# Expert weights of two routed layers: one load per matrix with 8 KB pieces, or two loads with 4 KB pieces

## The chip, the cores and the metric

The kernel runs on one core of a Trainium2 chip. The metric is device microseconds for one execution, median of several runs. Before the change it is 3028.47 us (three runs, 3026.65 to 3029.53).

## The reference, cut to what matters

Two transformer-like blocks follow each other on 1024 tokens of width 1024. Each ends in a routed layer of experts; only these two layers are touched. The first has 16 experts, the second 32, and each token goes to two of them:

```
h = silu(x @ w_gate[e]) * (x @ w_up[e])     # 1024 -> 256
y = (h @ w_down[e]) * weight of the token   # 256 -> 1024
out[token] += y
```

Every expert has three matrices of float32: gate and up are 1024 x 256, down is 256 x 1024, so each is 1 MB (1,048,576 bytes). The rest of each block (attention, convolutions, a recurrent branch, projections) is the same before and after.

## The kernel before, in words

`run_experts` (L1501) does one routed layer, and is called twice: with the name moe1_run for the first block and moe2_run for the second; in the trace both show as moe_run. Router logits are turned into a list of blocks. A block is up to 128 token slots of one expert. The profiled execution worked through 24 blocks in the first layer and 34 in the second.

The loop handles two blocks per pass, p = 0 and p = 1, and each p has its own buffers: `raw[p][j]` for the three matrices as loaded (j = 0 gate, 1 up, 2 down), `hi_up`, `lo_up`, `hi_dn`, `lo_dn` for the two float32r parts into which each matrix is split, `x[p]` for the tokens of the block and `y[p]` for its result. So a raw buffer is filled for block b + 2 once block b has been split. What each engine does for a block, in the order written in the code:

- **SP** issues the loads of the weights (`load`, L1597 and L1598). In the loop it reads the expert's number into a register, and for each j it waits until DVE has made the low part from the buffer (`s_lo[j]`), then issues one transfer. In memory a matrix is laid out so that each of the 128 partitions takes 8 KB in one piece.
- **ACT** rounds each raw matrix to the high part (`round_up`, L1798, and `round_down`, L1805, whose instructions are at L1802 and L1809), after waiting for the load on `s_raw[p][j]`. Each transfer adds 16 to that semaphore, so the wait is for 16 * i + 16 in pass i. ACT also copies turned tokens out of PSUM (L1816), applies silu (L1823), rounds the middle (L1827), and writes the weighted result y (L1834).
- **DVE** subtracts to get the low parts (L1967), which frees the raw buffer, and makes the low parts of the tokens and the middle.
- **PE** turns the tokens (L1723), multiplies them with gate and up in three products per pair of parts (L1739), turns the middle (L1749) and multiplies it with down (L134).
- **POOL** issues the row transfers: it gathers the tokens of block b + 4 (L1647; a row is 4 KB) and scatters the result of block b with an addition into memory (L1657). Scatters may hit the same rows, so each waits until the previous one has landed.

Before the loop, the six matrices of the first two blocks are loaded while DVE still computes the routing. After the loop of SP the last scatters are awaited (L1621).

Of the kernel before, what the change touches and what calls it, by code (L numbers as in the profile page):

```python
# [1500 lines left out]
def run_experts(nc, cst, name, experts, logits, w1, w3, w2, v_d, h_d):  # L1501
# [17 lines left out]
    with stage(nc, name) as st:  # L1519
        shape = [[P, KD, HID], [P, KD, HID], [P, KH, D]]  # L1520
        raw = [[st.sb(f"w{j}_{p}", shape[j]) for j in range(3)] for p in range(2)]
# [49 lines left out]
        s_raw = [[st.sem(f"w{j}_loaded{p}") for j in range(3)] for p in range(2)]  # L1571
# [17 lines left out]
        def more(eng):  # L1589
            return eng.value_load(passes[0:1, 0:1], min_val=E // 2 - 1, max_val=NB // 2 - 1)  # L1590

        with nc.Block() as block:
            @block.sync
            def _(sp):
                ws = [w.rearrange("e (p c) n -> p e c n", p=P) for w in (w1, w3, w2)]

                def load(p, j, e):  # L1597
                    sp.dma_start(raw[p][j][:], ws[j][:, e].rearrange("p a c n -> p (a c) n")).then_inc(s_raw[p][j], 16)  # L1598

                def expert_of(i, p):  # L1600
                    return bass.ds(sp.value_load(expert[0:1, bass.ds(2 * i + p, 1)], min_val=0, max_val=E - 1), 1)

                for p in range(2):
                    for j in range(3):
                        load(p, j, slice(p * (E - 1), p * (E - 1) + 1))
                sp.wait_ge(s_list, 1)
                for p in range(2):
                    e = expert_of(1, p)
                    for j in range(3):
                        sp.wait_ge(s_lo[j], p + 1)  # L1610
                        load(p, j, e)
                n = more(sp)
                with sp.Fori(1, n) as i:
                    for p in range(2):
                        e = expert_of(i + 1, p)
                        for j in range(3):
                            sp.wait_ge(s_lo[j], 2 * i + p + 1)
                            load(p, j, e)
                for p in range(2):
                    sp.wait_ge(s_st[p], 16 * n + 16)  # L1620
                sp.sem_inc(s_go, 1)  # L1621
# [172 lines left out]
            @block.scalar  # L1794
            def _(act):
                act.sem_inc(s_y, Y0)

                def round_up(i, p, j, first=False):  # L1798
                    act.wait_ge(s_raw[p][j], 16 * i + 16)
                    if not first:  # L1800
                        act.wait_ge(s_up, 2 * i + p - 1)
                    act.copy(hi[p][j], raw[p][j][:]).then_inc(s_hi[j], 1)  # L1802

                def round_down(i, p, first=False):
                    b = 2 * i + p  # L1805
                    act.wait_ge(s_raw[p][2], 16 * i + 16)
                    if not first:
                        act.wait_ge(s_down, b - 1 + DOWN0)
                    act.copy(hi[p][2], raw[p][2][:]).then_inc(s_hi[2], 1)  # L1809

                def round_rows(i, p, first=False):
                    b = 2 * i + p
                    if not first:
                        act.wait_ge(s_up, b - 1)
                    act.wait_ge(s_turn, b + 1)
                    act.copy(xT[p][0][:].rearrange("p c t -> p (c t)"), turn[:]).then_inc(s_xh, 1)  # L1816

                def gate(i, p, first=False):
                    b = 2 * i + p
                    act.wait_ge(s_up, b + 1)  # L1820
                    if not first:
                        act.wait_ge(s_he, b)
                    act.activation(sil[:], up[p][:, 0:HID], ACT.Silu).then_inc(s_sil, 1)  # L1823

                def round_middle(i, p):
                    act.wait_ge(s_hturn, 2 * i + p + 1)
                    act.copy(hT[0][:].rearrange("p c t -> p (c t)"), hturn[:, 0:HID]).then_inc(s_hh, 1)  # L1827

                def copy_results(i, p, first=False):
                    b = 2 * i + p  # L1830
                    if not first:
                        act.wait_ge(s_st[p], 16 * i)
                    act.wait_ge(s_down, b + 1 + DOWN0)
                    act.mul(y[p][:], down[:], place_w[:, bass.ds(b, 1)]).then_inc(s_y, 1)  # L1834

                for p in range(2):
                    for j in range(2):
                        round_up(0, p, j, True)
                    if p == 0:
                        round_down(0, 0, True)  # L1840
                act.wait_ge(s_diff, 1)
                act.activation(gx[:], gx[:], ACT.Exp).then_inc(s_exp, 1)
                act.activation(ex[:], ex[:], ACT.Exp).then_inc(s_exp, 1)
                round_rows(0, 0, True)
                round_rows(0, 1, True)
                gate(0, 0, True)
                act.wait_ge(s_list, 1)
                n = more(act)

                def one_pass(i, first=False):  # L1850
                    for p in range(2):
                        nxt = (i + p, 1 - p)
                        round_up(i + 1, p, 0)
                        round_middle(i, p)
                        round_rows(i + 1, p)
                        round_up(i + 1, p, 1)
                        gate(*nxt)
                        round_down(*nxt)
                        copy_results(i, p, first)

                act.wait_ge(s_weights, 1)
                one_pass(0, True)
                with act.Fori(1, n) as i:
                    one_pass(i)
                round_down(n, 1)
                round_middle(n, 0)
                gate(n, 1)
                copy_results(n, 0)
                round_middle(n, 1)
                copy_results(n, 1)  # L1870
# [819 lines left out]
```

## Time and profile before

| | |
|---|---|
| time, median of three runs | 3028.47 us |
| profiled execution | 3029.62 us, span of its instructions 3027.9 us, mean granted clock 0.947 |
| busy share over the span | PE 89%, DVE 49%, ACT 36%, POOL 29% |
| weight loads | 174 transfers of 1024 KB (72 in the first layer, 102 in the second) |
| hardware queue of SP | 195496 packets, 340.84 MB, 33.5% of 16 engines' span |
| software queue of POOL | 17280 packets, 33.60 MB, 4.5% |

How to read it: times are microseconds from the start of the span unless marked ns. The busy shares are means over stages with different limits, so the two expert layers are read by themselves. They lie at about 1020 to 1320 us and 2603 to 3028 us. Section 2 of the page cuts the span into 40 slices of 75.7 us; the mean share of the 16 DMA engines shows as 9 tenths in the slices that lie wholly inside these two layers (6 in the very last one), and as 5 tenths or fewer in all the others. An instruction's bracket tells how long its engine stood idle before it and what ended that.

### The profile page before, as it was taken

How to read it: one execution, taken by the hardware profiler on the slowest of the kernel's cores; microseconds unless marked ns; L12 is line 12 of the kernel's file. 1: busy time of each engine (PE TensorE's matmuls, PEld its weight loads, DVE VectorE, ACT ScalarE, POOL GpSimd, SP SyncE). 2: the span in 40 equal slices, each digit the busy share in tenths (PEclk: the TensorE clock that was granted, in tenths of full speed). 3: DMA queues.
4: the chain of work that ended last, by engine and by line, in shares of the span. 5: the costliest groups of instructions: out<-in, count | busy, mean ns of one | idle time of the engine just before them, and what ended most of it. 6: DMA issues, size and time to landing. Idle time of an engine off the chain costs nothing. (4 is left out here: it accounts for less than half of the span.)

```text
span 3027.9 us, 33907 instructions
## 1 busy us (share of the span) xinstructions
PE 2707.8 (89%) x12054; PEld 1990.5 (66%) x12054; DVE 1485.7 (49%) x1816; ACT 1095.9 (36%) x1437; POOL 868.6 (29%) x686
## 2 busy tenths in 40 slices
PE   4999897999999799849999799997999989798987
PEld 3899454767768677737555455555778768676775
DVE  4196342222123578752366544443424543577776
ACT  3012342000012277750233344431331332277775
POOL 1242422212122134512100232322333322145554
PEclk7999898999999799969999899998999999799999
DMA  3120112111114499952422232322112114499996
GB/s 93 30 56 15 41 35 60 35 48 48 35 35 168 165 341 357 350 169 82 176 63 63 73 83 58 83 64 75 41 42 55 48 49 162 154 333 338 316 320 203
DMA packets 212868, 375.64 MB, mean 124 GB/s; under 512 B 40760, under 2 KB 159880, under 8 KB 189992
## 3 DMA queue, kind: packets, MB, share of 16 engines
q1 hardware_dynamic: 195496, 340.84, 33.5%
q0 software_dynamic: 17280, 33.60, 4.5%
q8 instruction: 54, 0.88, 0.1%
q14 instruction: 38, 0.31, 0.0%
HBM read 326.80 MB, written 72.48 MB: 132 GB/s over the span
## 5 line engine op out<-in xcount | busy, mean ns | idle before, releaser
L1967 DVE TENSOR_TENSOR moe_run_w_low_up<-moe_run_w,moe_run_w_high_up 128x2048 fp32r<-128x2048 f32 x116 | 265.6, 2291 | 128.7 <-ACT moe_run_w_high_up L1802 126.3
L1802 ACT CAST moe_run_w_high_up<-moe_run_w 128x2048 fp32r<-128x2048 f32 x116 | 221.3, 1908 | 135.2 <-DMA moe_run_w<-w_gate 52.8
L1739 PE MATMUL moe_run_up<-moe_run_w_high_up,moe_run_xT_high 128*128 128x512 f32 x464 | 194.3, 419 | 37.0 <-issue 36.9
L134 PE MATMUL rnn_ps<-uT_again_high,rnn_w_high 128*128 128x512 f32 x512 | 201.2, 393 | 0.0
L134 PE MATMUL rnn_ps<-uT_again_low,rnn_w_high 128*128 128x512 f32 x512 | 199.4, 390 | 0.0
L134 PE MATMUL rnn_ps<-uT_again_high,rnn_w_low 128*128 128x512 f32 x512 | 199.2, 389 | 0.0
L1739 PE MATMUL moe_run_up<-moe_run_w_high_up,moe_run_xT_low 128*128 128x512 f32 x464 | 185.3, 399 | 0.0
L1739 PE MATMUL moe_run_up<-moe_run_w_low_up,moe_run_xT_high 128*128 128x512 f32 x464 | 185.3, 399 | 0.0
L1294 DVE TENSOR_TENSOR merge_gated<-merge_branch,merge_gate 128x512 f32<-128x512 f32 x48 | 33.2, 692 | 302.2 <-ACT merge_gate L1279 302.2
L134 PE MATMUL merge_gates<-uT_high,merge_wg_high 128*128 128x512 f32 x384 | 170.1, 443 | 0.0
L1140 ACT ACTIVATE mla_probs<-mla_scores 128x512 f32<-128x512 f32 x192 | 94.1, 490 | 196.1 <-PE mla_scores L1072 140.2
L1279 ACT ACTIVATE merge_gate<-merge_gates 128x512 f32<-128x512 f32 x48 | 28.8, 600 | 352.3 <-PE merge_branch L122 352.3
L1085 PE MATMUL mla_out<-mla_probs,mla_v 128*65 128x512 f32 (+3 forms) x384 | 154.6, 499 | 0.0
L1168 DVE TENSOR_REDUCE mla_piece_max<-mla_max 128x1 f32<-128x512 f32 (+1 forms) x192 | 100.4, 553 | 108.4 <-PE mla_max L1047 71.2
L134 PE MATMUL merge_gates<-uT_low,merge_wg_high 128*128 128x512 f32 x384 | 152.1, 396 | 0.0
L134 PE MATMUL merge_gates<-uT_high,merge_wg_low 128*128 128x512 f32 x384 | 150.9, 393 | 0.0
L122 PE MATMUL mla_scores<-mla_q_hi,mla_k_hi 97*128 97x512 f32 x192 | 120.2, 626 | 21.4 <-DMA mla_q_hi<-mla_neg_rows 21.4
L1647 POOL DMA_INDIRECT moe_run_x<-v,moe_run_rows x58 | 123.0, 2121 | 50.0 <-POOL moe_run_rows L1683 27.6
L1739 PEld LDWEIGHTS moe_run_up<-moe_run_w_high_up,moe_run_xT_high 128*128 128x128 f32 x464 | 88.8, 191 | 73.5 <-issue 56.8
L1967 DVE TENSOR_TENSOR moe_run_w_low_down<-moe_run_w,moe_run_w_high_down 128x2048 fp32r<-128x2048 f32 x58 | 132.4, 2282 | 0.0
L146 POOL CAST rnn_w_high<-rnn_raw 128x1024 fp32r<-128x1024 f32 x32 | 40.1, 1252 | 289.9 <-PE rnn_ps L134 243.1
L122 PE MATMUL merge_branch<-features,merge_wy 128*128 128x512 f32 x256 | 117.6, 592 | 0.0
(489 smaller groups left out, 6840.8 us busy)
## 6 DMA issues: line engine op xcount, KB each, us to landing
moe_run_w<-exp_w SPq DMA_DIRECT2D x72, 1024.0 KB, 9.3
moe_run_w<-w_gate SPq DMA_DIRECT2D x34, 1024.0 KB, 9.6
moe_run_w<-w_up SPq DMA_DIRECT2D x34, 1024.0 KB
moe_run_w<-w_down SPq DMA_DIRECT2D x34, 1024.0 KB
rnn_raw<-w_in SPq DMA_DIRECT2D x32, 512.0 KB, 3.9
merge_raw<-w_in SPq DMA_DIRECT2D x24, 512.0 KB, 3.9
out_h<-x SPq DMA_DIRECT2D x16, 512.0 KB, 4.6
v<-out_v SPq DMA_DIRECT2D x16, 512.0 KB, 2.9
```

Of the source, the lines that this page charges most:

```text
L122: last = pe.matmul(out, lhsT, rhs, start=(n == 0), stop=(n == len(pairs) - 1))
L134: last = pe.matmul(out, a, b, start=(k == 0), stop=(k == n - 1))
L146: own(eng.tensor_copy(high, raw))
L1085: pe.matmul(ps_o[n][0:DH + 1, first - a:b - a], v_aug[h % 2][0:rows, t, :], probs[g % R_P][0:rows, first - a:b - a], start=(t == 0), stop= ...
L1140: act.activation(probs[g % R_P][0:rows, first - a:b - a], ps_s[g % R_S][0:rows, first - a:b - a], ACT.Exp).then_inc(s_exp, 1)
L1168: dve.tensor_reduce(pm[:, i, n:n + 1], ps_m[g % R_M][:, 0:b - a], AX.X, ALU.max).then_inc(s_mxfree, 1)
L1279: act.activation(sg[u % NB][:], ps_g[u % NB][:], ACT.Sigmoid).then_inc(s_sg, 1)
L1294: dve.tensor_tensor(pr[b][:], ps_y[b][:], sg[b][:], ALU.mult).then_inc(s_done, 1)
L1647: pool.indirect_dma_start(out=x[p][:], out_offset=None, in_=v_d, in_offset=bass.IndirectOffsetOnAxis(ap=rows[p][:, 1:2], axis=0), bounds_c ...
L1739: last = pe.matmul(up[p][:], a, w, start=(h == 0 and k == 0), stop=(h == 1 and k == 3 * HK - 1))
L1802: act.copy(hi[p][j], raw[p][j][:]).then_inc(s_hi[j], 1)
L1967: dve.tensor_tensor(lo[p][j], raw[p][j][:], hi[p][j].bitcast(F32), ALU.subtract).then_inc(s_lo[j], 1)
```

## The change

Each weight matrix is loaded by two transfers: the first brings the first half of every partition's 8 KB, the second the other half. Each adds 16 to the same semaphore, so that the full matrix is there at 32 per pass, and ACT's two waits count accordingly. For gate and up the half is 4 of the 8 rows that a partition holds, for down 1 of 2. The buffers, the order of the loads and all else stay.

```diff
@@ run_experts, SP @@
                 def load(p, j, e):
-                    sp.dma_start(raw[p][j][:], ws[j][:, e].rearrange("p a c n -> p (a c) n")).then_inc(s_raw[p][j], 16)
+                    w, c = ws[j][:, e].rearrange("p a c n -> p (a c) n"), shape[j][1] // 2
+                    sp.dma_start(raw[p][j][:, 0:c], w[:, 0:c]).then_inc(s_raw[p][j], 16)
+                    sp.dma_start(raw[p][j][:, c:], w[:, c:]).then_inc(s_raw[p][j], 16)
@@ run_experts, ACT @@
                 def round_up(i, p, j, first=False):
-                    act.wait_ge(s_raw[p][j], 16 * i + 16)
+                    act.wait_ge(s_raw[p][j], 32 * i + 32)
...
                 def round_down(i, p, first=False):
                     b = 2 * i + p
-                    act.wait_ge(s_raw[p][2], 16 * i + 16)
+                    act.wait_ge(s_raw[p][2], 32 * i + 32)
```

## Rows read from the trace of the kernel before

**Rows 1.** Busy time by stretch: engines' us (count), granted clock, DMA share, GB/s.
```profile
1130.00:1180.00 50.00, 45.40 (x208) 35.29 (x208) 41.35 (x30) 38.74 (x33) 21.57 (x15) 1.00 1.01 360
...
2670.00:2740.00 70.00, 63.44 (x299) 50.10 (x298) 54.84 (x39) 53.24 (x46) 31.71 (x19) 1.00 0.95 341
...
2880.00:2950.00 70.00, 62.74 (x287) 49.52 (x286) 53.28 (x37) 49.60 (x44) 38.00 (x19) 0.98 0.91 320
```

**Rows 2.** Timeline of SP's issues, second layer: start, us, line, transfer.
```profile
2779.88 0.33 SPq L1598 DMA_DIRECT2D moe_run_w<-w_down  x1
2781.12 0.33 SPq L1598 DMA_DIRECT2D moe_run_w<-w_gate  x1
2781.55 0.56 SPq L1598 DMA_DIRECT2D moe_run_w<-w_up  x1
2791.24 0.33 SPq L1598 DMA_DIRECT2D moe_run_w<-w_down  x1
...
2802.81 0.33 SPq L1598 DMA_DIRECT2D moe_run_w<-w_down  x1
```

**Rows 3.** Timeline of ACT and DVE around the same block.
```profile
2788.32 1.11 ACT L1834 ACTIVATE moe_run_y<-moe_run_down,moe_run_place_weights 128x1024 f32<-128x1024 f32 x1
...
2791.48 1.90 ACT L1802 CAST moe_run_w_high_up<-moe_run_w 128x2048 fp32r<-128x2048 f32 x1 [2.05 <-DMA moe_run_w<-w_gate]
...
2796.02 1.91 ACT L1802 CAST moe_run_w_high_up<-moe_run_w 128x2048 fp32r<-128x2048 f32 x1 [1.44 <-DMA moe_run_w<-w_up]
...
2797.96 2.29 DVE L1967 TENSOR_TENSOR moe_run_w_low_up<-moe_run_w,moe_run_w_high_up 128x2048 fp32r<-128x2048 f32 x1 [0.78 <-ACT moe_run_w_high_up L1802]
...
2800.50 2.28 DVE L1967 TENSOR_TENSOR moe_run_w_low_down<-moe_run_w,moe_run_w_high_down 128x2048 fp32r<-128x2048 f32 x1
```

**Rows 4.** Waits of ACT, 2590 to 3028 us: us in total, times, longest.
```profile
ACT moe_run_w_high_up L1802 <- DMA moe_run_w<-w_gate: 52.8, 31, 9.0
ACT moe_run_w_high_up L1802 <- DMA moe_run_w<-w_up: 29.5, 25, 2.1
```

**Rows 5.** Chain that ended last, in order of time: start, us, what.
```profile
2785.09 10.12 DMA out<-moe_run_y,moe_run_rows
...
3006.95 6.05 DMA out<-moe_run_y,moe_run_rows
...
3013.89 4.81 DMA out<-moe_run_y,moe_run_rows
```

**Rows 6.** Timeline of POOL: scatters that bound the counts, one inside, the last.
```profile
1084.07 1.60 POOL L1657 DMA_INDIRECT h<-moe_run_y,moe_run_rows  x1 [6.39 <-PE moe_run_turn L1723]
...
1292.82 1.61 POOL L1657 DMA_INDIRECT h<-moe_run_y,moe_run_rows  x1 [3.60 <-DMA h<-moe_run_y,moe_run_rows]
...
2669.94 1.60 POOL L1657 DMA_INDIRECT out<-moe_run_y,moe_run_rows  x1 [5.51 <-DMA out<-moe_run_y,moe_run_rows]
...
2796.10 1.61 POOL L1657 DMA_INDIRECT out<-moe_run_y,moe_run_rows  x1 [3.96 <-DMA out<-moe_run_y,moe_run_rows]
...
2988.24 1.60 POOL L1657 DMA_INDIRECT out<-moe_run_y,moe_run_rows  x1 [3.57 <-DMA out<-moe_run_y,moe_run_rows]
...
3019.55 1.57 POOL L1657 DMA_INDIRECT out<-moe_run_y,moe_run_rows  x1 [3.87 <-DMA out<-moe_run_y,moe_run_rows]
```

**Rows 7.** Stretches with loads alone: two of 8 KB, two of 4 KB pieces.
```profile
1025.00:1033.00 8.00, 1.22 (x4) 0.93 (x4) 6.67 (x28) 5.69 (x3) 0.00 (x0) 0.50 1.01 427
...
2605.00:2617.00 12.00, 2.07 (x4) 1.17 (x4) 10.14 (x29) 6.96 (x4) 2.36 (x6) 0.50 1.01 424
...
1327.00:1330.00 3.00, 0.00 (x0) 0.00 (x0) 1.01 (x1) 0.39 (x1) 0.00 (x0) 0.50 1.03 416
...
910.00:912.00 2.00, 2.00 (x10) 1.65 (x9) 0.00 (x0) 0.00 (x0) 0.00 (x0) 1.00 0.99 395
```

**Rows 8.** Timeline of ACT: the last two results of the second layer.
```profile
3010.48 1.11 ACT L1834 ACTIVATE moe_run_y<-moe_run_down,moe_run_place_weights 128x1024 f32<-128x1024 f32 x1 [2.51 <-PE moe_run_down L134]
...
3015.59 1.11 ACT L1834 ACTIVATE moe_run_y<-moe_run_down,moe_run_place_weights 128x1024 f32<-128x1024 f32 x1 [3.73 <-PE moe_run_down L134]
```

## The prediction

> **What bounds the kernel now.** I read the busy shares by stretch first, inside the two expert stages alone, since only they are touched. In both, the 16 DMA engines are the fullest resource: their share is 1.01 in a stretch inside the first stage, 0.95 and 0.91 in two of the second, while PE, DVE and ACT show gaps [rows 1]. Next, the issues of SP in the second stage: per block of 128 slots three loads of 1 MB go out almost together, the down matrix when DVE has finished with its buffer, gate and up 1.2 to 1.7 us later, and then SP waits some 10 us for the next free buffer [rows 2]. Third, the engines that consume them: ACT's rounding of a gate matrix waits 2.05 us for the load, that of an up matrix 1.44 us [rows 3], and over the stage this is 52.8 us in 31 waits and 29.5 us in 25 [rows 4]. So the weights come late in nearly every block. From the up load's landing to the next burst of issues the path is ACT's cast at 2796.02 (1.91 us), DVE's low part (2.29 us) and DVE's low part of the down matrix, which ends at 2802.78; SP issues at 2802.81 [rows 2, 3]. That is 6.8 us. The up matrix landing at 2796.02 had been issued at 2781.55, and by the time it lands the next burst (2791.24 and just after) is 4.8 us old: there is always a load queued behind the one that is awaited, so the loop is paced by how fast the DMA engines get through their queue, not by the latency of one transfer.
>
> A second chain looks just as binding. The chain of waits that ended last runs from scatter to scatter: POOL issues each only when the one before has landed, about 10.1 us under weight traffic, but 6.05 and 4.81 us at the end, when no weights are loaded [rows 5]. Issue to issue it is (1292.82 - 1084.07) / 19 = 10.99 us in the first stage and (2988.24 - 2669.94) / 28 = 11.37 us in the second [rows 6]. Yet the result of the scatter at 2796.10 was ready at 2788.32 + 1.11 = 2789.43 and waited 6.7 us [rows 3, 6]; nothing that makes results waits for the scatter (its y buffer is needed again two blocks, some 22 us, later). So I take the scatter chain as a queue behind the production of results, and the weights on the DMA engines as the pace.
>
> **The change part by part.** *Bytes.* None are added or removed; 3 x 1.049 MB = 3.146 MB of weights per block stay.
>
> *Pieces.* 8 KB per partition becomes 4 KB: 256 pieces per matrix instead of 128, hence 24 more per DMA engine and block. Their price I take from stretches where the engines did nothing else. Weight loads of 8 KB pieces ran at 427 GB/s over 8 us and 424 over 12 us at share 1.01; loads with 4 KB pieces ran at 416 GB/s over 3 us at share 1.03, and at 395 at share 0.99 [rows 7]. A block's weights cost 3.146 MB / 427 to 424 = 7.37 to 7.42 us before; at 416 they cost 7.56 us, at 395 7.96 us. So the price per block lies between 0 (if the 4 KB stretches only lost time between transfers) and 0.59 us; I take 7.56 less the mean 7.40 = 0.16 us, from the 416 row, because it is the one as fully busy as the rows of 8 KB. Below 0 I exclude for the transfer itself: over 2 us or more no stretch of 4 KB pieces that I read is faster than those of 8 KB. The Trainium skill ("DMA: Bandwidth & Descriptors", section "Why small descriptors are slow") gives a fixed overhead of about 3 cycles a packet; at its 850 MHz that is an estimate of 24 x 3.5 ns = 0.085 us a block, or 4.6 us over 54 blocks, in the same direction as the rows and smaller.
>
> *Where it is paid.* The first two blocks' weights of each stage load while DVE routes tokens, so there it costs nothing: if that cover were gone, six matrices would cost 0.3 us. The first stage has 24 blocks (72 loads), the second 34, so 22 + 32 = 54 blocks pay: 54 x 0.16 = 8.6 us. In the second stage the mean share leaves 5 to 9% of the engines idle, but the casts wait there as well, so I charge it in full; both ends (0 or all of 32 x 0.16 = 5.1 us) stay in the range.
>
> *Issues.* Three more per block on SP, 0.33 to 0.56 us each [rows 2], so the last piece of a burst goes out about 1.3 us later. It hides behind the 4.8 us for which the queue is still busy at a burst. Nothing but these loads stands in SP's stream in the loop. Uncovered it would cost 54 x 1.3 = 70 us.
>
> *Waits.* ACT's count goes from 16 to 32 per matrix, one wait as before; both halves must have landed, and the second is the end of the same bytes. Behind it on ACT stand the gate, the middle's cast and y, as before. Cost 0.
>
> *Sharing with gathers and scatters.* POOL's row transfers run beside the weights. A scatter in traffic takes 10.12 us against 4.81 to 6.05 without [rows 5], so about 4 to 5 us of it are weight pieces ahead of or between its own rows. With half as long pieces I estimate half of that, 2 us, less per scatter. Since results wait for it only at the end, this is worth little: the last result was ready at 3015.59 + 1.11 = 3016.70 and its scatter went out at 3019.55, after the one before had landed [rows 6, 8]. That one waited from 3011.59 to 3013.89; sent 0.9 us after its result it would start at 3012.5, so the end moves by -1.4 us. I take this; the bounds are 0 and the 2.85 us that the last result waits.
>
> **Sum.** 8.6 - 1.4 = +7.2 us on the profiled execution of 3029.62 us (span 3027.9 us and 1.7 us around it), which gives 3036.8 us. That execution lies 1.15 us above the median of the runs, so against the median of 3028.47 us I forecast 3036 us, +0.25%. The late link stays the same: ACT waiting for gate and up.
>
> **The rivals.**
> 1. *Hidden in the second stage.* Its DMA share is only 0.91 to 0.95 [rows 1], so the longer pieces may fall into idle time and only the first stage's 22 x 0.16 = 3.5 us stay; with the -1.4 us, 3028.5 + 2.1 = 3030.6 us. Against it: the queue behind the awaited load is never empty there. A lower price per piece ends in the same place.
> 2. *The scatter chain is the pace (faster).* If, against my reading, results are held back by scatters, each scatter 2 us shorter speeds the loop until the DMA engines are full. The second stage could fall by its idle 5 to 9%, about 7% of 28 x 11.37 = 318 us, 22 us; the first, at 1.01, has nothing to give; less the 8.6 us for the pieces: -13 us, 3015 us. It decides as soon as a producer waits for a landing. For: it is the chain that ended last, and the share is below 1. Against: results wait 6.7 us for it, and ACT waits for weights, not for scatters. The Trainium skill ("DMA: Bandwidth & Descriptors", section "Queues, rings and completion order") says that an engine takes turns between queues packet by packet; by that rule smaller weight packets hand bandwidth to scatters. The 10.12 against 4.81 us agree with such sharing.
> 3. *Weights yield (slower still).* What the scatter gains the weights lose while it runs, 1 to 2 us a block. If the queue then runs dry before the next burst, part is lost for good; at 0.5 us a block in all the time is 3028.5 + 27 = 3055 us. The 4.8 us of queue at a burst speak against it.
> 4. *A fixed cost per transfer.* The Trainium skill ("DMA: Bandwidth & Descriptors", section "Rules for kernel authors") asks for 1 MB or more per transfer, and the fit in its section "Anatomy of one DMA", 2 us plus bytes / 436 GB/s, would as an estimate add 6 us to a block. Here three transfers a block with 4.4 us each by that fit would not fit into 11.37 us beside gathers and scatters, so transfers overlap and the rule does not bind. What the rows can price of it is the exposed issue time, 1.3 us a block: 3028.5 + 70 = 3099 us.
>
> **How the numbers follow.** Forecast (+4 to +16 us) 0.45; rival 1 0.30; rival 2 0.15; rival 3 0.07; rival 4 0.03. The measurement tells 0.2%, 6 us, from no change. Of the forecast's own spread 0.07 falls under 6 us. Faster: rival 2 and a little of rival 1, 0.17. Same: 0.28 + 0.07 = 0.35. Slower: 0.38 + 0.10 = 0.48. For the range I leave out 0.1 at either end: from 3012 us, which takes in rival 2 to a little beyond its middle, to 3047 us, which takes in 0.34 us a block; the forecast's own range is 3032 to 3044 us.
>
> **What would show it.** Right: in full stretches of the stages the DMA share at or above before with GB/s slightly lower; scatters landing in about 8 us; results waiting less than 6.7 us for their scatter; ACT still waiting for gate and up; blocks 0.1 to 0.3 us longer. Wrong: blocks shorter than 10.99 and 11.37 us (rival 2), or casts waiting longer with a lower DMA share (rivals 3 and 4).

## The result, and the profile after

The changed kernel takes 3063.39 us (median of four runs, 3054.36 to 3066.53) against 3028.9 us (four runs, 3026.65 to 3029.53): ratio 1.011, 95% interval 1.0087 to 1.0133. That is 34.5 us, 0.64 us for each of the 54 blocks that pay, where I had forecast 0.16 us and 3036 us in all, and it lies outside my range. The profiled execution of after took 3054.36 us (span 3052.6, 24.7 us longer than before), the shortest of the four; readings of its trace account for 24.7 us, not for all of the 34.5. Lines of the code have moved by two (ACT's casts are L1804, y is L1836, the scatter L1659).

Three lines of the page after: the hardware queue (packets, MB, share), and the chain that ended last, by engine and by line.

```profile
q1 hardware_dynamic: 220552, 340.85, 34.3%
...
PE 11%; issue 1%; DVE 1%; DMA 0%; POOL 0%; ACT 0%; POOLq 0%; DVEq 0%; ACTq 0%
PE moe_run_up L1741 6%; PE moe_run_down L134 3%; PE moe_run_turn L1725 1%; PE moe_run_hturn L1751 0%; DMA out<-moe_run_y,moe_run_rows 0%; DMA moe_run_x<-v,moe_run_token 0%; PE moe_run_hturn L1769 0%; POOL out L1659 0%; PE moe_run_down L1707
```

The bytes are the same, the packets 25056 more. Scatters, the "DMA out" of the last line, are at 0% of the chain; of the chain before, DMA was 11%:

```profile
DMA 11%; issue 1%; PE 1%; DVE 1%; POOL 0%; POOLq 0%; ACT 0%; DVEq 0%
```

Next, the windows of after that answer to [rows 1] and [rows 7], with a long one in each stage; columns as there.

```profile
1130.00:1180.00 50.00, 44.29 (x203) 34.15 (x202) 38.37 (x27) 34.53 (x30) 17.42 (x14) 1.00 1.02 344
2670.00:2740.00 70.00, 62.23 (x285) 49.04 (x283) 52.15 (x37) 50.20 (x43) 23.84 (x18) 0.98 0.96 328
2880.00:2950.00 70.00, 61.70 (x286) 47.94 (x285) 53.53 (x39) 49.88 (x44) 25.18 (x18) 1.00 0.91 305
...
1100.00:1280.00 180.00, 161.04 (x727) 126.93 (x726) 132.80 (x95) 128.58 (x112) 62.97 (x48) 0.96 0.99 335
2690.00:2970.00 280.00, 244.63 (x1097) 191.62 (x1098) 203.89 (x145) 194.19 (x168) 95.20 (x71) 0.96 0.93 316
1029.00:1037.00 8.00, 1.23 (x4) 0.93 (x4) 6.59 (x30) 5.69 (x3) 0.00 (x0) 0.50 1.02 378
2621.00:2633.00 12.00, 2.07 (x4) 1.17 (x4) 10.13 (x31) 6.91 (x4) 1.13 (x2) 0.50 1.01 377
```

The same two long windows of the kernel before:

```profile
1100.00:1280.00 180.00, 164.69 (x768) 130.81 (x767) 140.94 (x100) 135.90 (x117) 86.57 (x48) 0.99 0.99 357
2690.00:2970.00 280.00, 249.67 (x1151) 196.58 (x1150) 214.35 (x151) 204.80 (x175) 145.09 (x75) 0.99 0.92 326
```

Read the last two columns together. The engines are as busy as before (0.99 and 0.93 against 0.99 and 0.92), and move less: 335 against 357 GB/s, 316 against 326. The clearest rows are the two of loads alone: at a full share 378 and 377 GB/s, where 8 KB pieces ran at 427 and 424 [rows 7]. No scatter, gather or wait of the loop is in them.

ACT's, DVE's and POOL's waits from 2605 us to the end of after (columns as in [rows 4]):

```profile
POOL out L1659 <- ACT moe_run_y L1836: 112.2, 16, 10.0
DVE moe_run_w_low_up L1969 <- ACT moe_run_w_high_up L1804: 94.2, 39, 5.8
POOL out L1659 <- DMA out<-moe_run_y,moe_run_rows: 75.2, 15, 7.5
ACT moe_run_w_high_up L1804 <- DMA moe_run_w<-w_gate: 74.3, 28, 9.6
...
ACT moe_run_w_high_up L1804 <- DMA moe_run_w<-w_up: 4.2, 4, 2.3
```

and of the kernel before, from 2590 to 3028 us, those two that [rows 4] does not show:

```profile
POOL out L1657 <- DMA out<-moe_run_y,moe_run_rows: 148.0, 32, 7.8
DVE moe_run_w_low_up L1967 <- ACT moe_run_w_high_up L1802: 80.7, 56, 3.4
```

ACT waits for gate and up as long as before in sum (78.5 against 82.3 us), now nearly all of it for gate; the loss shows one link on, where DVE waits 13.5 us more for ACT's part. POOL waited 148.0 us for earlier scatters and now 75.2; it waits for results instead. The timeline of POOL after, inside and at the end, beside the last result on ACT:

```profile
2791.07 1.61 POOL L1659 DMA_INDIRECT out<-moe_run_y,moe_run_rows  x1 [9.53 <-ACT moe_run_y L1836]
...
3044.30 1.57 POOL L1659 DMA_INDIRECT out<-moe_run_y,moe_run_rows  x1 [3.62 <-DMA out<-moe_run_y,moe_run_rows]
```

```profile
3041.89 1.11 ACT L1836 ACTIVATE moe_run_y<-moe_run_down,moe_run_place_weights 128x1024 f32<-128x1024 f32 x1 [3.73 <-PE moe_run_down L134]
```

The last result waits 3044.30 - 3043.00 = 1.3 us for its scatter, before 2.85. Over all scatters the time from a result to its scatter has a median of 1.0 and 1.1 us in the two stages, before 4.9 and 6.6. From scatter to scatter, over the same 19 and 28 intervals as in [rows 6],

```profile
1087.55 1.60 POOL L1659 DMA_INDIRECT h<-moe_run_y,moe_run_rows  x1 [5.41 <-DMA h<-moe_run_y,moe_run_rows]
...
1308.70 1.61 POOL L1659 DMA_INDIRECT h<-moe_run_y,moe_run_rows  x1 [6.48 <-DMA h<-moe_run_y,moe_run_rows]
...
2683.68 1.60 POOL L1659 DMA_INDIRECT out<-moe_run_y,moe_run_rows  x1 [4.44 <-ACT moe_run_y L1836]
...
3012.30 3.55 POOL L1659 DMA_INDIRECT out<-moe_run_y,moe_run_rows  x1 [7.27 <-DMA out<-moe_run_y,moe_run_rows]
```

it is 11.64 and 11.74 us, against 10.99 and 11.37: (0.65 x 19) + (0.37 x 28) = 22.7 of the 24.7 us.

### The profile page after: what moved, and what is told of

The parts are those of the page before. It is cut to its first block and busy times, and to the rows that moved or that the text cites. A ratio compares the mean times of both kernels' runs of the same rounds, so it can differ in the third digit from the quotient of the medians.

```text
span 3052.6 us, 34324 instructions
## 1 busy us (share of the span) xinstructions
PE 2723.0 (89%) x12054; PEld 2003.0 (66%) x12054; DVE 1483.4 (49%) x1816; ACT 1093.8 (36%) x1437; POOL 797.9 (26%) x686
## 5 line engine op out<-in xcount | busy, mean ns | idle before, releaser
L1804 ACT CAST moe_run_w_high_up<-moe_run_w 128x2048 fp32r<-128x2048 f32 x116 | 221.3, 1908 | 135.3 <-DMA moe_run_w<-w_gate 74.3
L134 PE MATMUL moe_run_down<-moe_run_w_high_down,moe_run_hT_high 128*128 128x512 f32 x232 | 100.8, 435 | 55.3 <-issue 51.5
```

The lines of the kernel that those rows point to most:

```text
L134: last = pe.matmul(out, a, b, start=(k == 0), stop=(k == n - 1))
```

## The experiments

Three causes were open after the result. **H**: the two halves are read at different times, so each load reads 4 KB and leaves out 4 KB, the "holes", and the memory or the engines are slower for it. **N**: each further load costs. **P**: the shorter piece costs, only more than I had priced. Times of all runs are against the kernel before, run beside them (medians 3028.7 to 3030.0 us); ratios have 95% intervals. Runs that bring other weights or leave scatters out also work through 24 and 34 blocks.

### Pieces, loads and holes one at a time

*Two loads, 4 KB pieces, no holes*: each load is one unbroken half of a matrix; which features lie in which partition changes, and the token and middle turns follow.

```diff
-ws = [w.rearrange("e (p c) n -> p e c n", p=P) for w in (w1, w3, w2)]
+ws = [w.rearrange("e (h p c) n -> p e h c n", p=P, h=2) for w in (w1, w3, w2)]
...
-sp.dma_start(raw[p][j][:, 0:c], w[:, 0:c]).then_inc(s_raw[p][j], 16)
-sp.dma_start(raw[p][j][:, c:], w[:, c:]).then_inc(s_raw[p][j], 16)
+sp.dma_start(raw[p][j][:, 0:c], w[:, 0]).then_inc(s_raw[p][j], 16)
+sp.dma_start(raw[p][j][:, c:], w[:, 1]).then_inc(s_raw[p][j], 16)
```

> Two loads per matrix with 4 KB pieces as in the change, but the matrix is cut so that each load reads one unbroken half of it (512 KB); the order in which the tokens' features meet the weights' rows is changed to fit. Count of loads, of pieces and of waits is as in the changed kernel; only the 4 KB holes between the pieces of a load are gone. Theory H (the holes: all engines read every second 4 KB at a time, and that is slower): the loads before the loop go at 415 GB/s or more instead of 377 to 381, and the time is 3030 to 3040 us. Theory N (twice as many loads): 3055 to 3066 us, 380 GB/s. Theory P (short pieces as such): 3055 to 3066 us, 380 GB/s.

Measured 3033.98 us, ratio 1.0027 (1.0012 to 1.0041).

*One load, 4 KB pieces, one from each half of the matrix* (the same layout):

```diff
+sp.dma_start(raw[p][j][:].rearrange("p (h c) n -> p h (c n)", h=2), w).then_inc(s_raw[p][j], 16)
```

> One load per matrix, as before the change, but with 4 KB pieces: a partition takes one piece from each half of the matrix. Theory N (twice as many loads): as before, 3025 to 3035 us, 420 GB/s in the loads before the loop. Theory P (short pieces): 3055 to 3066 us, 380 GB/s. Theory H (holes): each engine alternates between two unbroken halves, so no holes: 3030 to 3045 us.

Measured 3042.21 us, ratio 1.0036 (1.0017 to 1.0055).

*Two loads with pieces of 7 KB and 1 KB*, 8 KB apart as in the change:

```diff
-w, c = ws[j][:, e].rearrange("p a c n -> p (a c) n"), shape[j][1] // 2
+w = ws[j][:, e].rearrange("p a c n -> p (a c n)")
+r, c = raw[p][j][:].rearrange("p c n -> p (c n)"), 7 * HID
```

> Two loads per matrix as in the change, but cut 7 KB and 1 KB of each partition's 8 KB instead of 4 and 4. Theory N (twice as many loads): 3055 to 3066 us, 380 GB/s before the loop. Theory P (short pieces): most bytes travel in 7 KB pieces, 3030 to 3045 us. Theory H (holes): a first load reads 7 of 8 KB and has hardly a hole, a second reads 1 KB of each 8: 3030 to 3050 us.

Measured 3050.53 us, ratio 1.0077 (1.0057 to 1.0096).

*One load in memory order, cut into 4 KB pieces* by a gap of 64 bytes in the buffer:

```diff
-raw = [[st.sb(f"w{j}_{p}", shape[j]) for j in range(3)] for p in range(2)]
+raw = [[st.sb(f"w{j}_{p}", [P, 2, KH * BANK + 16])[:, :, 0:KH * BANK] for j in range(3)] for p in range(2)]
```

> One load per matrix, read in the order of memory as before, but its buffer has a gap of 64 bytes in the middle of each partition's 8 KB, so the pieces are 4 KB and 256 per load. Theory H (holes) and theory N (twice as many loads): 3028 to 3040 us, 415 GB/s or more before the loop; the price of the pieces alone is 24 x 5 ns a block, 7 us. Theory P (short pieces): 3055 to 3066 us, 380 GB/s.

Measured 3043.36 us, ratio 1.0051 (1.0035 to 1.0067).

Together: without holes 4 KB pieces cost 0.27 to 0.51%, and two loads (0.27%) no more than one (0.36 and 0.51%). So N falls, and P has in whole times about the size that I had given it, or up to twice that: 8 to 15 us, 0.15 to 0.29 us a block. In windows of 8 and 12 us of the loads ahead of the loops, these three runs read 398 to 416 GB/s, the change 378 and 377. What is left of the change's 1.1%, 18 to 26 us, needs the holes or something that comes with them. The single load with the gap came out 3 us above the range of H and N. The uneven halves, 21 us slower than before, hit no range: 0.5 us above that of H, 5 below those of N, 6 above that of P, so they decide nothing.

### The loads by themselves

SP loads the six matrices of the first two blocks (6.29 MB) again and again before each layer, while no other loads run (the routing on DVE falls beside the first set), and awaits each set.

```diff
+def timed(pieces):
+    for eng, dst, src in pieces:
+        eng.dma_start(dst, src).then_inc(s_try, 16)
+    ...
+    sp.wait_ge(s_try, seen)
```

> The kernel before, with trial loads added ahead of each expert stage, while nothing else runs: the same six matrices (6.29 MB) are loaded in seven ways, each way waited for before the next, and all seven twice: (1) whole, 8 KB pieces; (2) halves as in the change, 4 KB pieces with 4 KB holes; (3) halves that are each unbroken in memory, 4 KB pieces; (4) quarters with 2 KB pieces and 6 KB holes; (5) quarters unbroken in memory; (6) the six first halves with holes, then the six second halves; (7) the first halves twice, read alone (also 6.29 MB); (8) first and second halves by turns from matrix to matrix. Theory H (holes): 1 takes about 15.5 us, 3 under 16.3, 2 about 17.5, 4 longer than 2, 5 close to 3 but for its pieces; 6 and 7 at least as long as 2. Theory N (count of loads): 2 = 3 = 6 = 7 = 8, about 17.5 us, 4 = 5, about 21 us. Theory P (short pieces): the same pairs equal.

The windows are cut from the first packet to the last of a set, in the order whole, halves with holes, unbroken halves, quarters with holes, unbroken quarters:

```profile
1018.77:1034.71 15.94, 2.24 (x9) 1.95 (x9) 13.44 (x46) 0.00 (x0) 3.21 (x11) 0.50 0.98 395
1036.14:1054.61 18.47, 1.80 (x10) 1.58 (x10) 1.03 (x6) 0.00 (x0) 0.00 (x0) 0.50 0.90 341
1056.03:1073.04 17.01, 0.00 (x0) 0.00 (x0) 0.00 (x0) 0.00 (x0) 0.00 (x0) 0.50 0.93 370
1074.46:1094.05 19.59, 0.00 (x0) 0.00 (x0) 0.00 (x0) 0.00 (x0) 0.00 (x0) 0.50 0.92 321
1095.49:1113.76 18.27, 0.00 (x0) 0.00 (x0) 0.00 (x0) 0.00 (x0) 0.00 (x0) 0.50 0.96 345
```

Means of the four such sets of this one execution: 15.99, 17.77, 16.84, 19.33 and 18.05 us. First halves of all six and then the second halves take 18.71 us, first and second by turns from matrix to matrix 17.94, and the first halves twice 18.71, so reading the same bytes again is no faster. N and P alone do not explain it, since loads of the same count and piece differ (17.77 and 16.84, 19.33 and 18.05): something that comes with the holes slows the loads with nothing beside them. But unbroken pieces cost more than H had expected (16.84 us, where it had less than 16.3).

*How far apart.* The same, with 4 or 8 KB pieces whose starts lie a given distance apart, and at the end first halves from SP and second halves from ACT at once.

```diff
+TRIALS = [(4, 4), (4, 8), (4, 12), (4, 16), (4, 20), (4, 8.5), (8, 8), (8, 16), (8, 24)]   # KB, KB apart
...
+src = flat[at:at + P * s].rearrange("(p m) -> p m", m=s)[:, 0:n]
```

> Loads of 6.29 MB measured alone before each routed layer, pieces of 4 or 8 KB per partition whose starts lie a given distance apart in memory, each distance twice, one after the other; the trial loads add time to the run as a whole. At the end first halves are issued from SP and second halves from ACT at the same time. Theory A (what is slow is starts at even multiples of 4 KB, since the 16 DMA engines work in step and then ask only for part of the memory): 4 KB pieces 8 and 16 KB apart take 18.5 us or more, 4 KB pieces 4, 8.5, 12 and 20 KB apart about 16.8 us; the 8 KB pieces 16 KB apart are slower than the unbroken ones (16.0 us), those 24 KB apart not. Theory B (any hole between neighbouring pieces hurts, wherever it is): all 4 KB distances but 4 KB take 17.8 us or more alike, and 8 KB pieces with holes take over 16.5 us, 16 and 24 KB apart alike. Both halves at once from two queues: near 16.8 us if neighbouring halves need only be read at about the same time, near 18 us if the order within one queue is what counts.

One set each, in that order, then the two queues at once:

```profile
1022.05:1038.48 16.43, 2.73 (x11) 2.44 (x12) 13.93 (x46) 0.00 (x0) 3.21 (x11) 0.50 0.99 383
1039.95:1058.82 18.87, 1.27 (x8) 1.05 (x7) 0.58 (x4) 0.00 (x0) 0.00 (x0) 0.50 0.93 334
1060.25:1076.92 16.67, 0.00 (x0) 0.00 (x0) 0.00 (x0) 0.00 (x0) 0.00 (x0) 0.50 0.98 377
1078.34:1096.79 18.45, 0.00 (x0) 0.00 (x0) 0.00 (x0) 0.00 (x0) 0.00 (x0) 0.50 0.95 341
1098.23:1114.80 16.57, 0.00 (x0) 0.00 (x0) 0.00 (x0) 0.00 (x0) 0.00 (x0) 0.50 0.98 379
1116.21:1132.66 16.45, 0.00 (x0) 0.00 (x0) 0.00 (x0) 0.00 (x0) 0.00 (x0) 0.50 0.98 383
1134.12:1150.03 15.91, 0.00 (x0) 0.00 (x0) 0.00 (x0) 0.00 (x0) 0.00 (x0) 0.50 0.97 395
1151.48:1167.62 16.14, 0.00 (x0) 0.00 (x0) 0.00 (x0) 0.00 (x0) 0.00 (x0) 0.50 0.97 390
...
1351.51:1367.95 16.44, 0.00 (x0) 0.00 (x0) 0.00 (x0) 0.00 (x0) 0.00 (x0) 0.50 0.98 382
```

Theory A holds for 4 KB pieces and B falls: means of four sets, again of one execution, are 16.74 us at 4 KB, 18.90 at 8, 16.50 at 12, 18.26 at 16, 16.47 at 20 and 16.54 at 8.5 KB. Holes do no harm; a spacing of 8 or 16 KB does. At 16 KB it falls a little short of the 18.5 us expected. 8 KB pieces take 16.0 to 16.1 us at any of the three spacings, 16 KB too, where A had expected a loss. The set of 4 KB pieces 8 KB apart reads first halves only, so it answers to the 18.71 us above and not to the change, which goes from first to second half (17.77). Both halves at once from two queues take 16.44 and 16.48 us, nearly as fast as the whole; two queues without the spacing were not tried.

### The spacing in the loop

The change with its two loads, 4 KB pieces and holes, but pieces 7.5 KB apart (1920 elements):

```diff
-w, c = ws[j][:, e].rearrange("p a c n -> p (a c) n"), shape[j][1] // 2
+w, r = (w1, w3, w2)[j].rearrange("e k n -> e (k n)")[e], raw[p][j][:].rearrange("p c n -> p (c n)")
...
+far = w[:, h * 1024:h * 1024 + P * 1920].rearrange("a (p m) -> p (a m)", m=1920)
+sp.dma_start(r[:, h * 1024:(h + 1) * 1024], far[:, 0:1024]).then_inc(s_raw[p][j], 16)
```

> Two loads per matrix in the loop, each with 4 KB pieces that leave holes as in the change, but 7.5 KB apart instead of 8 KB; the weights that arrive are therefore not those of the reference, the bytes and instructions are. Theory A (starts at multiples of 8 KB are what is slow): within 6 us of the two unbroken halves, 3034 us, i.e. 3028 to 3042. Theory B (holes as such, or smaller pieces that yield to scatters): as the changed kernel, 3055 to 3067 us.

Measured 3036.83 us, ratio 1.0019 (1.0005 to 1.0033). In whole times, half a KB less between the starts takes back the change's loss but for what 4 KB pieces cost anyway: the longest of the ten executions took 3042.68 us, the shortest of the change 3054.36. (Beside the spacing one more thing differs: the two loads of a matrix overlap by half a KB a piece.) The six matrices ahead of each loop, from their first packet to their last, show it too; the change, then this run:

```profile
1025.05:1042.72 17.67, 3.70 (x15) 3.30 (x15) 14.96 (x50) 9.63 (x6) 3.20 (x11) 0.50 0.95 355
2618.68:2636.40 17.72, 2.07 (x4) 1.17 (x4) 14.83 (x43) 9.62 (x6) 3.39 (x12) 0.50 0.97 355
...
1017.33:1033.99 16.66, 2.96 (x12) 2.67 (x12) 14.16 (x47) 9.65 (x6) 3.21 (x11) 0.50 0.97 377
2608.49:2625.21 16.72, 2.08 (x4) 1.18 (x4) 13.87 (x42) 9.61 (x6) 3.39 (x12) 0.50 0.96 377
```

Unbroken halves took 16.81 and 16.33 us there, the kernel before 15.93 and 16.31. This run's long windows:

```profile
1100.00:1280.00 180.00, 158.47 (x727) 124.80 (x727) 133.06 (x95) 128.21 (x111) 62.79 (x48) 0.98 0.99 342
2690.00:2970.00 280.00, 247.37 (x1131) 193.49 (x1130) 209.65 (x150) 200.32 (x173) 100.61 (x74) 0.99 0.93 322
```

342 and 322 GB/s at shares of 0.99 and 0.93, between the change (335, 316) and before (357, 326): of the 22 and 10 GB/s that the change loses, 15 and 4 are lost here as well. The loops themselves, from the first result on ACT to the last, say the same. First the change (its last result, at 3041.89, is shown above), then this run:

```profile
1074.93 1.12 ACT L1836 ACTIVATE moe_run_y<-moe_run_down,moe_run_place_weights 128x1024 f32<-128x1024 f32 x1 [0.52 <-PE moe_run_down L134]
...
1326.64 1.11 ACT L1836 ACTIVATE moe_run_y<-moe_run_down,moe_run_place_weights 128x1024 f32<-128x1024 f32 x1 [3.72 <-PE moe_run_down L134]
...
2672.03 1.12 ACT L1836 ACTIVATE moe_run_y<-moe_run_down,moe_run_place_weights 128x1024 f32<-128x1024 f32 x1 [0.62 <-PE moe_run_down L134]
```

```profile
1066.80 1.12 ACT L1837 ACTIVATE moe_run_y<-moe_run_down,moe_run_place_weights 128x1024 f32<-128x1024 f32 x1 [0.52 <-PE moe_run_down L134]
...
1320.42 1.11 ACT L1837 ACTIVATE moe_run_y<-moe_run_down,moe_run_place_weights 128x1024 f32<-128x1024 f32 x1 [5.27 <-PE moe_run_down L134]
...
2661.55 1.12 ACT L1837 ACTIVATE moe_run_y<-moe_run_down,moe_run_place_weights 128x1024 f32<-128x1024 f32 x1 [0.61 <-PE moe_run_down L134]
...
3026.84 1.11 ACT L1837 ACTIVATE moe_run_y<-moe_run_down,moe_run_place_weights 128x1024 f32<-128x1024 f32 x1 [3.73 <-PE moe_run_down L134]
```

That is 251.7 and 369.9 us with the change and 253.6 and 365.3 here; with unbroken halves it is 252.7 and 363.9, before 239.3 and 358.4. So of the 23.9 us that the change adds to the loops in its trace, 21.2 and 18.9 come without the spacing of 8 KB. The traced executions of the change and of this run lie 14.9 us apart, and some 12 us of that fall ahead of the first layer and between the layers, where the kernels are alike. Whole times of four and ten executions thus give most of the loss to the spacing, and the traces, one execution each, do not bear this out in the loops.

### Twice the cost?

*Four loads of 2 KB pieces, 8 KB apart*, in the loop:

```diff
+r, c = raw[p][j][:].rearrange("p c n -> p (c n)"), 2 * HID
+for q in range(4):
+    sp.dma_start(r[:, q * c:(q + 1) * c], w[:, q * c:(q + 1) * c]).then_inc(s_raw[p][j], 16)
```

> Four loads per matrix in the loop, 2 KB pieces with 6 KB between them. By the trial loads (19.33 us against 15.99 for six matrices) the holes' theory gives 1.67 us a block, 54 blocks: +60 to +90 us, about 3090 to 3120 us, and a full DMA share throughout with fewer GB/s (about 310 in the first layer). Number of loads (rival N: each load beyond three costs 0.2 us a block): nine more than before, +97 us, with a lower share of the DMA engines. Short pieces alone (rival P, as predicted 0.16 us a block, three times as many more pieces): +26 us, 3055 us.

Measured 3067.57 us, ratio 1.0126 (1.0099 to 1.0154): +38 us, between the +26 of short pieces and the +60 to +90 of the holes, so none of the three sizes holds. N falls again (+97).

*Four unbroken quarters*:

```diff
+part = w[:, q * P * c:(q + 1) * P * c].rearrange("a (p m) -> p (a m)", m=c)
+sp.dma_start(r[:, q * c:(q + 1) * c], part).then_inc(s_raw[p][j], 16)
```

> Four loads per matrix in the loop, 2 KB pieces, each load an unbroken 256 KB quarter (the rows land in other partitions than the reference wants them). If the time of the loads alone sets the loop, 18.05 us for six matrices puts it a little above the changed kernel (17.77 us): 3060 to 3075 us. If the spacing of 8 KB is what the loop pays for, it lies well under the four loads with holes (3067.6 us) and under the changed kernel (3063.4 us): 3035 to 3050 us.

Measured 3055.44 us, ratio 1.0095 (1.0067 to 1.0122), between the two expectations. By whole times, at 2 KB the spacing costs 12 us and the piece 27; at 4 KB it was some 26 and 8. The medians' order, before, unbroken halves, unbroken quarters, change, quarters with holes, is that of the loads alone but for quarters that take more alone (18.05 us) than the change's halves (17.77) and less in the loop. The loop follows the loads alone in direction, not in size.

### Or weights that yield to scatters?

Rows of the scatters left out by their bound, before and after:

```diff
-bounds_check=S - 1, oob_is_err=False, compute_op=ALU.add).then_inc(s_st[p], 16)
+bounds_check=0, oob_is_err=False, compute_op=ALU.add).then_inc(s_st[p], 16)
```

> The kernel before with nearly all rows of the scatters left out by their bound (only row 0 is written), so that the results of the routed layers are not added; issues, waits and loads stay. Holes' theory: the weights are the pace and run with 4 MB less traffic per layer beside them, 10 to 50 us faster than before (2980 to 3020 us). Rival 3 (weights yield to scatters) expects the same here; what tells the two apart is the difference to the run with the changed loads.

> The changed kernel with the same rows of the scatters left out. Holes' theory: the price of the holes is paid in the loads themselves, so it stays 20 to 40 us slower than the kernel before with the scatters' rows left out. Rival 3 (smaller weight pieces hand their turn to scatters, and the loads are late for that): without the rows to yield to, at most 8 us slower than that kernel, the price that was forecast for the pieces.

Measured 2969.8 us (ratio 0.9805, 0.9783 to 0.9828) and 2979.41 us (0.9840, 0.9814 to 0.9865): the first lies below the range expected of it (2980 to 3020), and the two are 9.6 us apart, about what rival 3 allows and half of the least that the holes' theory asked. But the pair can't decide. Before, first stage:

```profile
1130.00:1180.00 50.00, 48.65 (x230) 38.60 (x230) 42.28 (x31) 41.02 (x36) 21.01 (x15) 1.00 0.91 342
```

PE is busy for 48.65 of 50 us and the DMA engines for 0.91: the bound has moved, and slower loads now fall into their idle time. So the pair was run again with one more load per block (the down matrix, into a buffer that nothing reads) to make the DMA engines the bound:

```diff
+def again(e):
+    w, t = ws[2][:, e].rearrange("p a c n -> p (a c n)"), tail[:]
+    for h in range(1):   # 2 for the changed kernel, with halves
+        sp.dma_start(t[:, h * 2048:(h + 1) * 2048], w[:, h * 2048:(h + 1) * 2048]).then_inc(s_again, 16)
...
+sp.wait_ge(s_again, 32 * i + (16 * p))
+again(e)
```

> The kernel before with the scatters' rows left out by their bound, and with one more load per block of the down matrix, whole, into a buffer that nothing reads: 4.19 MB of weights per block, so that the DMA engines and not PE set the period. At the 370 GB/s per full share seen in the run without scatters and 0.52 MB gathered, a block takes about 12.7 us against 9.9: 3100 to 3150 us, with a DMA share of 0.98 or more. It is the base for the next run.

> The changed kernel with the same scatters left out and the same extra load, by two transfers of 4 KB pieces as the others. Theory A (the loads themselves are slower): 54 blocks times 4/3 of the 0.45 to 0.64 us that the change costs, 32 to 46 us slower than the kernel before with the extra load, at the same full share and 4 to 6% fewer GB/s. Rival 3 (the loads only yield to the scatters' rows): those rows are gone, so 12 us at most.

Measured 3032.43 us (ratio 1.0012, 0.9997 to 1.0027) and 3070.77 us (1.0140, 1.0106 to 1.0174). The base was misjudged by 70 us and more: without scatters the engines move 409 and 395 GB/s, not 370. The long windows of the one and of the other:

```profile
1100.00:1280.00 180.00, 163.61 (x747) 127.14 (x746) 138.65 (x99) 131.38 (x113) 69.71 (x49) 0.99 1.01 409
2690.00:2970.00 280.00, 250.69 (x1146) 195.32 (x1144) 210.90 (x150) 201.88 (x175) 111.65 (x75) 0.99 0.99 395
```

```profile
1100.00:1280.00 180.00, 155.04 (x701) 120.21 (x699) 128.67 (x91) 122.78 (x108) 61.64 (x47) 0.98 1.01 382
2690.00:2970.00 280.00, 240.90 (x1092) 187.28 (x1092) 199.67 (x142) 190.82 (x166) 96.61 (x72) 0.98 1.00 377
```

38.3 us apart, as theory A had it (32 to 46), at an equal share of the engines and with 5 to 7% fewer GB/s. With no rows to yield to the loss is all there; rival 3's mechanism falls. This pair does not tell spacing from shorter pieces, since it has both or neither.

## Why the prediction was wrong

**Pieces, the step that failed.** I took "7.56 less the mean 7.40 = 0.16 us, from the 416 row, because it is the one as fully busy as the rows of 8 KB". The change's loads were slower than that at the same share of the engines, and cost 0.64 us a block. In loads alone, 4 KB pieces that are unbroken in memory cost (16.84 - 15.99) / 2 = 0.42 us a block, and starts 8 KB apart a further (17.77 - 16.84) / 2 = 0.47 us. In whole times of the kernel, unbroken halves cost 0.15 us a block and pieces 7.5 KB apart 0.11 (0.19% of 3029 us over 54), near what the 416 row gave. But that row's load, rows of activations of 4 KB each, is unbroken in memory, and the change's loads are not: their pieces start 8 KB apart. A term was missing. By whole times it is the change less the 7.5 KB spacing, 1.1% - 0.19% = 0.91%, 28 us or 0.51 us a block (0.36 to 0.66 by the two intervals); that is three times the term I had, and the bound of 0.59 us for both was too low as well. How the loss divides stays open, though: the traced loops give 19 to 21 of their 24 us to the shorter pieces, 0.35 to 0.39 us a block, and by them the 0.16 us itself was the error. I had the layout before me (each partition takes 8 KB "in one piece"), and did not ask whether the load that I took a price from reads memory in the pattern that the new load would.

**Where it is paid: roughly.** Both stages pay: scatter to scatter +0.65 and +0.37 us in the profiled execution. The idle share of the second stage did not absorb it, so rival 1 is out, though that stage paid less.

**Issues and waits: right.** Two loads cost no more than one, and the doubled wait count nothing that can be seen; rival 4 is out. (The fit that rival 4 takes from the Trainium skill, "DMA: Bandwidth & Descriptors", section "Anatomy of one DMA", is given there for transfers that POOL issues; the loads here are SP's.)

**Scatters: right in kind.** They are a queue behind the results: results now wait about 1 us for them, and blocks became longer, not shorter, which ends rival 2. At the end of the kernel 1.55 us was gained, where I had 1.4. But the scatter itself shortened less than the 2 us of my estimate: from issue to landing its median went from 10.5 to 9.7 us in the second stage. They now start at once because they are 0.8 us shorter and results come 0.4 us further apart (11.60 after 11.22, over the same 28 blocks).

**What would show it** was half useful. Of the line for "right", the share as before, the lower GB/s, results waiting less for their scatter and ACT waiting for gate and up came out; but scatters landed in 9.7 us and not in about 8, and blocks were 0.65 and 0.37 us longer, not 0.1 to 0.3, which alone gave the size away. The line for "wrong" asked for a lower share, which did not come. With the spacing's term of the whole times the forecast would have been 3028.5 + 54 x (0.16 + 0.51) = 3065 us. Of the rivals' times, rival 3's 3055 us lies nearest to the measured one, by luck, since its mechanism fell.

## What to carry to other kernels

A price per piece taken from another load holds only if that load walks memory alike: compare where successive pieces start, not only how long they are. When a load is cut in two, cut it into unbroken parts, or, with 4 KB pieces, keep starts off a spacing of 8 or 16 KB; a busy share that stays while GB/s falls is the sign to look for. And before an experiment takes work out of a loop to isolate a cost, see that the resource in question will still be the bound.

## What the runs showed of the hardware

4 KB pieces read from HBM with starts 8 or 16 KB apart took 18.90 and 18.26 us for 6.29 MB, those 4, 8.5, 12 or 20 KB apart 16.47 to 16.74 us (7.5 KB, ahead of the loops, 16.66 and 16.72), and 8 KB pieces took 16.0 to 16.1 us at 8, 16 and 24 KB. What the slow ones share is that all starts of a load lie alike against a grid of 8 KB, so that it touches every second 4 KB at most and always the same side; an 8 KB piece touches both. The less the two sides are read together, the longer the 6.29 MB take: 16.44 and 16.48 us with both halves at once from two queues, 17.77 with a matrix's second half right behind its first, 18.71 with all first halves ahead of all second ones. That the two sides are served by different parts of the memory is my inference, which no run here shows.

The Trainium skill ("DMA: Bandwidth & Descriptors", section "Latency and other measured facts") reports the like at larger sizes, for copies between HBM tensors: rows of 16 KB run at 207 GB/s at a pitch of 512 KB, at 164 at 2 MB and at 103 at 4 MB, a pitch of 4 MB padded by 4 KB gets 214, and channel aliasing is named there as an inference. The traces here agree in kind, at a far smaller distance; there 192 bytes of padding did not help, and here half a KB less did.

Left open: how the loop's loss divides between the spacing and the shorter pieces. Whole times give the spacing 0.51 us a block, near the 0.47 us of loads alone, and unbroken 4 KB pieces 0.15 to 0.29, below their 0.42; the traced loops give the spacing 0.05 to 0.09 us and the pieces the rest. At 2 KB both make the spacing the smaller part: 12 us by whole times, 9.7 us by the traced loops (638.1 us with holes, 628.4 unbroken), 0.2 us a block where loads alone pay (19.33 - 18.05) / 2 = 0.64; why is open too. No kernel of these beat the kernel before with its whole computation in place.
